# Mixture-of-experts stage in pairs: 64 rooms per expert on two column tiles, eight weight slots, contiguous weights, overflow blocks

## The chip, the cores and the metric

The kernel runs on one core of a Trainium2 chip. The metric is the device time of one execution in microseconds (us), as the median of several runs. Lower is better. PE is TensorE, DVE VectorE, ACT ScalarE, POOL GpSimd and SP SyncE. PE is fed by weight loads (PEld), which put the stationary operand in place.

## The reference

Two blocks of two layers each, all in fp32, on 512 tokens of 1024 values (and 256 context tokens in the first block): attention of several kinds, a convolution, SwiGLU. The change lies in the second block, whose two layers each end with a mixture of experts:

```python
def hierarchical_moe(x, w_coarse, b_coarse, w_fine, b_fine, w_gate, w_up, w_down):
    xt = x.reshape(B * S, D)                       # 512 x 1024
    coarse = (xt @ w_coarse + b_coarse)            # 4 groups, one is chosen
    p_group, g_idx = lax.top_k(softmax(coarse), 1)
    fine = xt @ w_fine + b_fine                    # 8 experts in each group
    top_val, top_idx = lax.top_k(fine_g, TOP_K)    # two experts of that group
    gate = softmax(top_val) * p_group
    ...
    hid = silu(ragged_dot(xs, w_gate, sizes)) * ragged_dot(xs, w_up, sizes)
    ys = ragged_dot(hid, w_down, sizes) * gate
    out = segment_sum(ys, tok)
```

There are 32 experts in a layer. Each has w_gate and w_up of 1024 x 512 and w_down of 512 x 1024, 2 MB each, 6.29 MB in all (201 MB a layer). 512 tokens choose two experts each, so 1024 rooms are filled. With the reference's own inputs the 32 experts of the first such layer get between 4 and 77 tokens, those of the second between 8 and 70. In each layer two experts get more than 64 (77 and 67; 70 and 66), and none more than 128.

## The kernel before

The five engines run the same list of stages (`STAGES`). At the end of each stage every engine waits for the counters of ACT and DVE (`stage_act`, `stage_dve`). The order of weight loads is one queue, SP's; small loads and gathers go through POOL's. The last stages are r0_route, r0_experts, r0_norm, three of a Fourier mixer, and r1_route, r1_experts, r1_norm.

**Routing** (`route`). POOL loads the router's weights, small tables and the gain and bias rows of the coming layer norm, and stores x to a buffer `xs` in HBM. PE makes the logits (L886), DVE the choice, PE the rank of each token in its expert (L893, L896). DVE derives `mo_RK`, the token's room in the expert, and `mo_np`, the number of passes of 128 rooms.

**List building** (`one_pass`, first half). For each expert DVE compares a row of room numbers to `mo_RK`, 4 times 128 columns (L1772), two experts deep. PE multiplies the 128-column result by `mo_F`, which holds token number, target row and gate weight (L906). DVE turns the result into index lists for all experts (L1776 to L1783).

**Experts** (`one_pass`, second half), in a loop over pairs of experts, each expert by itself with 128 rooms, whatever it needs. POOL gathers x rows by an indirect DMA (L1882), PE turns them (L913), ACT copies (L1198). PE makes the gate product in bank 0 and the up product in bank 1 (both L921), ACT takes silu (L1212), DVE multiplies (L1791), PE turns h (L938), ACT copies it (L1216), PE makes y (L950), DVE scales it (L1795) and POOL scatters it to `y` in HBM (L1896). PE's order is: up(e), turn x(e+1), turn h(e), gate(e+1), down(e). So the copy of h has the next gate product to hide behind.

**Weights** come in 6 slots of 16 KB per partition (`MOE_RING_KB`), three per expert. Gate and up arrive in runs of 512 values (2 KB), down in runs of 1024 (4 KB). SP issues a load as soon as the product that read its slot is done (`gu_full`, `y_full`). The first loads of a layer are issued while the stages before still run, as far as their slots are free.

**Further passes** (`more_passes`): every engine loads the number of passes from `mo_npi` and repeats all for the next 128 rooms if it is above one. **After the stage** SP waits for `y_complete` and loads y back, and DVE adds it to x and normalises (`moe_norm`).

Outside these stages a helper records products (L531), transposes (L571) and the mod product, which has two columns of weights (L581). L732 is a product with 64 columns of weights.

Of the kernel before, what the change touches and what calls it, by code (L numbers as in the profile page):

```python
# [21 lines left out]
P = 128  # L22
# [12 lines left out]
NE = 32  # L35
BIG_IDX = 4096.0
NEG = -1e30
DVE_PER_PASS = 8


def constants():
# [41 lines left out]
    c["iota"] = np.tile(np.arange(P, dtype=f), (P, 1))  # L83
    c["tok"] = (np.arange(NT_X)[None] * P + np.arange(P)[:, None]).astype(f)
# [3 lines left out]
def build(nc, A, stop):  # L88

    ctx = ExitStack()  # L90
    with ctx:
# [29 lines left out]
        MOE_RING_KB = RING_KB + [128]  # L121
# [92 lines left out]
        mo_xg, mo_xgT = region(144, 2, D), region(152, KD, P)  # L214
        mo_sg, mo_h, mo_hT, mo_y = region(156, 512), region(158, 512), region(160, 4, P), region(162, 2, D)
        mo_sel, mo_F = region(170, 8, P), region(174, NT_X, NE, 4)
        mo_RK, mo_cnt = region(176, NT_X, NE), region(176.5, 8)
        mo_idxf, mo_gate = region(176.75, 2, NE + 1), region(177.25, NE)
        mo_idx = region(177.5, 2, NE + 1).bitcast(I32)
        mo_np, mo_npi = region(178, 8), region(178.125, 8).bitcast(I32)  # L220
        mo_L, mo_C8 = region(178.25, NT_X, 36), region(179, NT_X, 8)
        mo_m8, mo_ix, mo_ixf = region(179.25, NT_X, 8), region(179.5, NT_X, 8).bitcast(U32), region(179.75, NT_X, 8)
        mo_G, mo_FS, mo_t8 = region(180, NT_X, 4), region(180.25, NT_X, 8), region(180.5, NT_X, 8)
        mo_A1, mo_A2, mo_A = region(180.75, NT_X, NE), region(181.25, NT_X, NE), region(181.75, NT_X, NE)
        mo_s = region(182.25, 16, NT_X)
        mo_wr, mo_bias = region(183, KD, 36), region(184.25, 36)
        mo_before, mo_iota, mo_tok = region(184.5, 2, P), region(185.5, P), region(186, NT_X)
        mo_meta = region(186.25, NE, 4)
        mo_y12 = region(144, 2, NT_X, D)
        rows_moe = Rows(187, 0)  # L230
# [35 lines left out]
        def route_loads(m):  # L266
# [4 lines left out]
                    (mo_tok, A["tok"])]  # L271
# [208 lines left out]
        def more_passes(eng, m, one_pass):  # L480

            eng.wait_ge(stage_dve, STAGES.index(f"r{m}_experts"))
            n = eng.value_load(mo_npi[0:1, 0:1], min_val=1, max_val=NT_X)
            with eng.If(n > 1):
                with eng.Fori(1, n) as p:
                    one_pass(p)

# [4 lines left out]
        def _(pe):  # L492
# [408 lines left out]
            def experts(m):  # L901
                def one_pass(p):
                    for e in range(NE):
                        pe.wait_ge(M(m, "sel_ready"), NE * p + e + 1)
                        for t in range(NT_X):
                            ins = nc.tensor.matmul(psum[:, 7, 4 * e:4 * e + 4], mo_sel[:, 4 * (e % 2) + t],  # L906
                                                   mo_F[:, t, e], start=t == 0, stop=t == NT_X - 1)
                        ins.then_inc(M(m, "sel_used"), 1)

                    def turn_x(xg_n, b):  # L910
                        pe.wait_ge(M(m, f"xg_ready{b}"), xg_n * 16)
                        for k in range(KD):
                            ins = nc.tensor.transpose(flat(2, D)[:, tiles(k)], mo_xg[:, b, tiles(k)], ident)  # L913
                        ins.then_inc(M(m, "xt_full"), 1)

                    def gate_or_value(i, b, part):

                        w = region(MOE_RING_KB[3 * b + part], KD, 512)
                        pe.wait_ge(M(m, f"w_ready{3 * b + part}"), ((NE // 2) * p + i + 1) * 16)
                        for k in range(KD):  # L920
                            ins = nc.tensor.matmul(psum[:, part, :], mo_xgT[:, k], w[:, k],  # L921
                                                   start=k == 0, stop=k == KD - 1)
                        ins.then_inc(M(m, ("g_full", "gu_full")[part]), 1)

                    def gate(i, b):
                        pe.wait_ge(M(m, "xgT_ready"), (NE + 1) * p + i * 2 + b + 1)
                        pe.wait_ge(M(m, "gu_free"), NE * p + i * 2 + b + 1)
                        gate_or_value(i, b, 0)

                    def two_experts(i, last):  # L930

                        for b in range(2):
                            e = NE * p + i * 2 + b
                            gate_or_value(i, b, 1)
                            turn_x((17 * p + i + 2) if b == 1 else (16 * p + i + 1), 1 - b)
                            pe.wait_ge(M(m, "h_ready"), e + 1)
                            for k in range(4):
                                ins = nc.tensor.transpose(psum[:, 4, tiles(k)], mo_h[:, tiles(k)], ident)  # L938
# [1081 lines left out]
```

## Time and profile before

| what | us |
|---|---|
| median of 3 runs | 4754.01 |
| lowest and highest | 4752.91, 4754.54 |
| span of the profiled execution | 4750.9 |
| PE busy in it | 4059.4 |
| DVE busy in it | 1552.0 |
| mean DMA rate over it | 140 GB/s |

The profiled execution's own time is not listed apart from its span; the median lies 3.1 us above the span. Busy time of PE includes waiting inside the pipeline. An fp32 matmul appears as two matmul instructions, each with its weight load. The mean ns of an instruction is longer than the step from one start to the next, as they overlap.

### The profile page before, as it was taken

How to read it: one execution, taken by the hardware profiler on the slowest of the kernel's cores; microseconds unless marked ns; L12 is line 12 of the kernel's file. 1: busy time of each engine (PE TensorE's matmuls, PEld its weight loads, DVE VectorE, ACT ScalarE, POOL GpSimd, SP SyncE). 2: the span in 40 equal slices, each digit the busy share in tenths (PEclk: the TensorE clock that was granted, in tenths of full speed). 3: DMA queues.
4: the chain of work that ended last, by engine and by line, in shares of the span. 5: the costliest groups of instructions: out<-in, count | busy, mean ns of one | idle time of the engine just before them, and what ended most of it. 6: DMA issues, size and time to landing. Idle time of an engine off the chain costs nothing. (4 is left out here: it accounts for less than half of the span.)

```text
span 4750.9 us, 37824 instructions
## 1 busy us (share of the span) xinstructions
PE 4059.4 (85%) x14762; PEld 2478.2 (52%) x14762; DVE 1552.0 (33%) x2822; ACT 797.6 (17%) x1094; POOL 177.9 (4%) x214
## 2 busy tenths in 40 slices
PE   7979889979688876899694979999995979999993
PEld 2457468759424454687573555444442455444441
DVE  1354452254425365422546641000003141000003
ACT  0025122223201041222221201111110101111110
POOL 0000000000000000000000000000100000001000
PEclk9989999989889898999896668999997968999997
DMA  9010213225551200132121025877883125878872
GB/s 328 3 45 1 73 36 103 95 73 178 177 185 44 73 1 14 53 104 90 66 87 58 10 83 181 289 284 281 290 285 145 44 101 190 290 275 293 290 286 89
DMA packets 324213, 664.26 MB, mean 140 GB/s; under 512 B 21784, under 2 KB 93657, under 8 KB 323544
## 3 DMA queue, kind: packets, MB, share of 16 engines
q1 hardware_dynamic: 298240, 622.42, 37.0%
q0 software_dynamic: 25824, 39.84, 2.6%
q8 instruction: 95, 1.56, 0.1%
q14 instruction: 54, 0.44, 0.0%
HBM read 673.61 MB, written 39.94 MB: 150 GB/s over the span
## 5 line engine op out<-in xcount | busy, mean ns | idle before, releaser
L921 PE MATMUL psum<-ring,arena 128*128 128x512 f32 x2048 | 909.2, 597 | 31.6 <-ACT arena L1198 31.6
L921 PEld LDWEIGHTS psum<-ring,arena 128*128 128x128 f32 x2048 | 385.1, 190 | 508.3 <-issue 461.1
L531 PE MATMUL psum<-ring,arena 128*128 128x512 f32 (+1 forms) x1376 | 553.6, 563 | 36.1 <-ACTq L444 16.7
L531 PEld LDWEIGHTS psum<-ring,arena 128*128 128x128 f32 x1376 | 264.4, 194 | 314.3 <-issue 289.6
L612 PE MATMUL psum<-high_rounded,ring_rounded 128*128 128x512 f32 (+1 forms) x1056 | 380.3, 360 | 50.0 <-DVE ring_rounded L1369 49.8
L1795 DVE TENSOR_SCALAR arena<-psum,arena 128x1024 f32<-128x1024 f32 x64 | 82.2, 1284 | 968.9 <-PE psum L950 968.9
L613 PE MATMUL psum<-low_rounded,ring_rounded 128*128 128x512 f32 (+1 forms) x1056 | 376.8, 357 | 0.0
L614 PE MATMUL psum<-high_rounded,ring_rounded 128*128 128x512 f32 (+1 forms) x1056 | 376.7, 357 | 0.0
L1369 DVE TENSOR_TENSOR ring_rounded<-ring,ring_rounded 128x4096 fp32r<-128x4096 f32 (+2 forms) x85 | 248.2, 2920 | 168.8 <-ACT ring_rounded L1065 167.6
L612 PE MATMUL psum<-ring_rounded,high_rounded 128*128 128x512 f32 (+1 forms) x632 | 247.0, 391 | 42.4 <-DVE low_rounded L1369 31.7
L612 PEld LDWEIGHTS psum<-high_rounded,ring_rounded 128*128 128x128 f32 x1056 | 202.0, 191 | 86.6 <-issue 46.7
L613 PE MATMUL psum<-ring_rounded,high_rounded 128*128 128x512 f32 (+1 forms) x632 | 245.2, 388 | 0.0
L614 PE MATMUL psum<-ring_rounded,low_rounded 128*128 128x512 f32 (+1 forms) x632 | 245.1, 388 | 0.0
L1198 ACT ACTIVATE arena<-psum 128x1024 f32<-128x1024 f32 x66 | 67.6, 1025 | 1033.5 <-PE psum L913 1033.5
L571 PE MATMUL psum<-ident,arena 128*128 128x128 f32 x592 | 96.7, 328 | 162.9 <-DVE arena L1330 108.6
L950 PE MATMUL psum<-arena 128*128 128x512 f32 x512 | 225.2, 592 | 2.2 <-ACT arena L1216 2.2
L950 PE MATMUL psum<-ring,arena 128*128 128x512 f32 x512 | 225.0, 592 | 0.0
L614 PEld LDWEIGHTS psum<-high_rounded,ring_rounded 128*128 128x128 f32 x1056 | 202.4, 192 | 27.6
L613 PEld LDWEIGHTS psum<-low_rounded,ring_rounded 128*128 128x128 f32 x1056 | 202.6, 192 | 27.1
L581 PE MATMUL psum<-ring,arena 128*2 128x512 f32 x384 | 169.8, 605 | 48.3 <-ACTq L444 28.7
L1065 ACT ACTIVATE ring_rounded<-ring 128x4096 fp32r<-128x4096 f32 (+2 forms) x85 | 205.6, 2419 | 5.2 <-DVEq L444 2.6
L571 PEld LDWEIGHTS psum<-ident,arena 128*128 128x128 f32 x592 | 86.1, 172 | 179.2 <-DVE arena L1330 78.4
(272 smaller groups left out, 4102.9 us busy)
## 6 DMA issues: line engine op xcount, KB each, us to landing
ring<-in_expert_w_gate SPq DMA_DIRECT2D x64, 2048.0 KB, 9.2
ring<-in_expert_w_up SPq DMA_DIRECT2D x64, 2048.0 KB, 14.0
ring<-in_ffn_w_in SPq DMA_DIRECT2D x66, 1024.0 KB, 7.6
ring<-in_expert_w_down SPq DMA_DIRECT2D x32, 2048.0 KB, 8.3
arena<-in_expert_w_down SPq DMA_DIRECT2D x32, 2048.0 KB, 8.3
ring<-in_ada_w SPq DMA_DIRECT2D x24, 2048.0 KB, 13.5
ring<-in_ffn_w_out SPq DMA_DIRECT2D x15, 2048.0 KB, 7.7
ring<-in_w_in_even SPq DMA_DIRECT2D x5, 2048.0 KB, 7.9
```

What stands on the lines that cost most here:

```text
L531: ins = nc.tensor.matmul(psum[:, b, 0:n], lhs(t, kk), w[:, kk, :], start=kk == 0, stop=kk == k - 1)
L571: ins = nc.tensor.transpose(flat(b, n * P)[:, tiles(k)], src(t, k), ident)
L581: ins = nc.tensor.matmul(psum[0:2, b, :], c_silu[:, k], slot(i)[:, k], start=k == 0, stop=k == KD - 1)
L612: nc.tensor.matmul(out, aH, bH, start=start, stop=False)
L613: nc.tensor.matmul(out, aH, bL, start=False, stop=False)
L614: return nc.tensor.matmul(out, aL, bH, start=False, stop=stop)
L921: ins = nc.tensor.matmul(psum[:, part, :], mo_xgT[:, k], w[:, k], start=k == 0, stop=k == KD - 1)
L950: ins = nc.tensor.matmul(psum[:, 5 + half, :], mo_hT[:, k], w[:, k, half * 512:half * 512 + 512], start=k == 0, stop=k == 3)
L1065: link(nc.scalar.activation(high, full, ACT.Copy), split_high)
L1198: chain(nc.scalar.activation(mo_xgT, flat(2, D).rearrange("p (a c) -> p a c", a=KD), ACT.Copy), M(m, "xgT_ready"))
L1369: link(V.tensor_tensor(low, full, high.bitcast(F32), ALU.subtract), split_low)
L1795: chain(V.tensor_scalar(mo_y[:, b], flat(5, D), mo_gate[:, bass.ds(i * 2 + b, 1)], None, ALU.mult), M(m, "y_ready"))
```

## The change

- **Pairs.** Two experts are computed together, with 64 rooms each (`CAP`). Rooms of the first are rows 0 to 63 of every tile, those of the second rows 64 to 127. A product is a matmul with 64 columns of weights for each expert (`lhs[:, k, half]`), written to partitions 0 to 63 or 64 to 127 of one bank, so each lies on its own column tile of PE. The two alternate: first and second expert for each k.
- **Units and slots.** Weights are laid out anew in HBM before the launch (`expert_parts`): each expert has 6 parts of 128 x 2048 values, half of gate, up or down each. A unit is the same part of both experts, 2 MB in runs of 8 KB, and goes to one of 8 slots. SP issues the next unit's load when the unit that used its slot is done (`w_used`).
- **PE's order** within a pair: four units of gate and up, turn x of the next pair, wait for h and turn it, wait for its copy, two units of down.
- **Wide list building.** 8 chunks of 4 experts; DVE makes a chunk's 1024 columns in one instruction. PE multiplies 64-column pieces, alternating halves of the partitions. Lists of the first two pairs come out after the first chunk.
- **Overflow.** Tokens beyond 64 in an expert go to overflow blocks of 64, at most 16. After pair 1 DVE plans them (`overflow`, some 54 instructions and 4 selections), and PE makes their lists. Two blocks form an iteration of a loop after the last pair. In it POOL gathers x and also the weights, 12 indirect DMAs of 1 MB.
- **Loads.** Gain and bias of the norm move from routing's loads on POOL to SP's queue, ahead of the reload of y.
- The pair loop is written out, no longer a loop of the engine.

```diff
-DVE_PER_PASS = 8
+CAP = 64
+NQ = NE // 2
+NB = 16
+NPARTS = 6
-        MOE_RING_KB = RING_KB + [128]
+        MOE_KB = RING_KB + [104, 120, 136]
+        NSLOT = len(MOE_KB)
-            LOADS[f"r{m}_route"] = route_loads(m) + norm_rows(rows_moe, m, "ln2_2")
-            Y_LOADS[f"r{m}_norm"] = [
+            LOADS[f"r{m}_route"] = route_loads(m)
+            Y_LOADS[f"r{m}_norm"] = norm_rows(rows_moe, m, "ln2_2") + [
...
+        def moe_slot(u):
+            return region(MOE_KB[u % NSLOT], 2, 4, 512)
...
 PE:
+                def choose(c, F, bank, col):
+                    pe.wait_ge(M(m, "sel_ready"), c + 1)
+                    for e in range(4):
+                        lo = CAP * (e % 2)
                         for t in range(NT_X):
+                            ins = nc.tensor.matmul(psum[lo:lo + CAP, bank, col + 4 * (e // 2):col + 4 * (e // 2) + 4],
+                                                   mo_sel[:, c % 2, t, e], F[:, t, 4 * (c % 8) + e],
+                                                   start=t == 0, stop=t == NT_X - 1)
+                    ins.then_inc(M(m, "sel_used"), 1)
+                def unit(r, u, ready, landed, lhs, bank):
+                    pe.wait_ge(M(m, f"{ready}{u % NSLOT}"), landed)
+                    w = moe_slot(u)
+                    for k in range(4):
+                        for i in range(2):
+                            half = slice(CAP * i, CAP * i + CAP)
+                            ins = nc.tensor.matmul(psum[half, bank, :], lhs[:, (4 * r if r in (1, 3) else 0) % KD + k
+                                                                            if r < 4 else k, half], w[:, i, k],
+                                                   start=k == 0 and r not in (1, 3), stop=k == 3 and r not in (0, 2))
+                    ins.then_inc(M(m, "w_used"), 1)
+                def two_experts(g, unit_at, ready, landed, following):
...
+                    for r in range(4):
+                        unit(r, unit_at(r), ready, landed(r), mo_xgT, r // 2)
+                    if following:
+                        following()
+                    pe.wait_ge(M(m, "h_ready"), g + 1)
+                    for k in range(4):
+                        ins = nc.tensor.transpose(psum[:, 4, tiles(k)], mo_h[:, tiles(k)], ident)
+                    ins.then_inc(M(m, "ht_full"), 1)
+                    pe.wait_ge(M(m, "hT_ready"), g + 1)
...
+                    for r in (4, 5):
+                        unit(r, unit_at(r), ready, landed(r), mo_hT, r + 1)
+                def go():
+                    for c in range(8):
+                        choose(c, mo_F, 7 if c else 6, 8 * c)
+                    turn_x(0, 0, 16)
+                    for g in range(NQ):
...
+                        two_experts(g, lambda r: 6 * g + r, "w_ready", lambda r: 16 * ((6 * g + r) // NSLOT + 1), nxt)
+                        if g == 1:
+                            for c in range(4):
+                                choose(8 + c, mo_Fo, 7, 64 + 8 * c)
...
 DVE:
+                def go():
+                    for c in range(8):
+                        choose(c, mo_RK)
+                        if c == 1:
+                            lists(1, 6, 0, 2)
+                    lists(8, 7, 2, NQ)
+                    for g in range(NQ):
+                        two_experts(g, g % 2, mo_gate[:, g:g + 1], 16 * (g // 2) if g >= 2 else None)
+                        if g == 1:
+                            overflow()
...
 POOL:
+                    for b in range(2):
+                        pool.wait_ge(M(m, f"y_stored{b}"), NQ // 2 * 16)
+                    def more(p):
+                        await_count(M(m, "cur_steps"), p * 2)
+                        await_count(M(m, "xt_full"), p + (NQ - 1))
+                        gather(0, mo_cur[:, 0:1])
+                        for r in range(NPARTS):
+                            await_count(M(m, "w_used"), p * NPARTS + (NQ - 2) * NPARTS + r + 1)
+                            for i in range(2):
+                                pool.indirect_dma_start(
+                                    out=region(MOE_KB[r], 2, 2048)[:, i], out_offset=None, in_=moe_rows(m),
...
+                        await_count(M(m, "y_ready"), p + NQ)
+                        scatter(0, mo_cur[:, 1:2])
+                        await_count(M(m, "y_stored0"), (p + NQ // 2) * 16)
...
 SP:
+                for u in range(NQ * NPARTS):
+                    g, r = divmod(u, NPARTS)
+                    if u >= NSLOT:
+                        sp.wait_ge(M(m, "w_used"), u - NSLOT + 1)
...
+                    sp.dma_start(region(MOE_KB[u % NSLOT], 2, 2048),
+                                 A["moe_w"][m, 2 * g:2 * g + 2, r].rearrange("e p n -> p e n")).then_inc(
+                                     M(m, f"w_ready{u % NSLOT}"), 16)
...
+def expert_parts(gate, up, down):
+    gu = [w.reshape(2, NE, 2, 4, P, 512).transpose(0, 1, 2, 4, 3, 5) for w in (gate, up)]
+    dn = down.reshape(2, NE, 4, P, 2, 512).transpose(0, 1, 4, 3, 2, 5)
+    return np.concatenate([*gu, dn], axis=2).reshape(2, NE, NPARTS, P, 2048)
```

## Rows read from the trace of the kernel before

**Rows 1.** The page's busy totals and two of its lines of 40 slices.

```profile
PE 4059.4 (85%) x14762; PEld 2478.2 (52%) x14762; DVE 1552.0 (33%) x2822; ACT 797.6 (17%) x1094; POOL 177.9 (4%) x214
...
PE   7979889979688876899694979999995979999993
...
GB/s 328 3 45 1 73 36 103 95 73 178 177 185 44 73 1 14 53 104 90 66 87 58 10 83 181 289 284 281 290 285 145 44 101 190 290 275 293 290 286 89
```

**Rows 2.** Windows: stretch, then busy us of five engines, PE's clock, DMA share, GB/s.

```profile
core 0: us, PE busy (x) PEld busy (x) DVE busy (x) ACT busy (x) POOL busy (x), PEclk, DMA share, GB/s
20.00:40.00 20.00, 20.00 (x44) 3.78 (x43) 1.36 (x2) 0.00 (x0) 0.00 (x0) 1.00 1.05 387
1760.00:1780.00 20.00, 14.19 (x79) 10.11 (x78) 13.30 (x27) 8.38 (x15) 0.00 (x0) 1.00 0.00 0
2800.00:2870.00 70.00, 60.40 (x283) 60.29 (x283) 40.35 (x189) 0.20 (x1) 0.00 (x0) 0.50 0.08 31
2900.00:3600.00 700.00, 685.85 (x1834) 318.04 (x1833) 60.55 (x61) 86.41 (x106) 60.81 (x60) 1.00 0.78 280
3630.00:3640.00 10.00, 0.00 (x0) 0.00 (x0) 1.24 (x2) 0.00 (x0) 0.00 (x0) 0.50 1.03 424
```

**Rows 3.** Timeline of PE through one expert: start us, us, what, wait before.

```profile
3216.19 1.04 PE L913 MATMUL psum<-ident,arena 128*128 128x128 f32 x8
3217.21 0.66 PE L938 MATMUL psum<-ident,arena 128*128 128x128 f32 x4
3218.34 7.13 PE L921 MATMUL psum<-ring,arena 128*128 128x512 f32 x16 [0.47 <-ACT arena L1198]
3225.31 7.03 PE L950 MATMUL psum<-ring,arena 128*128 128x512 f32 x16
3232.18 7.03 PE L921 MATMUL psum<-ring,arena 128*128 128x512 f32 x16
3239.05 1.04 PE L913 MATMUL psum<-ident,arena 128*128 128x128 f32 x8
```

**Rows 4.** Groups by line from 2800 us on: busy, mean ns, idle before.

```profile
L921 PEld LDWEIGHTS psum<-ring,arena 128*128 128x128 f32 x2048 | 385.1, 190 | 508.3 <-issue 461.1 <-ACT arena L1198 47.2
...
L906 PE MATMUL psum<-arena 128*128 128x4 f32 x512 | 109.5, 354 | 7.8 <-DVE arena L1772 7.8
L906 PEld LDWEIGHTS psum<-arena 128*128 128x128 f32 x512 | 109.4, 333 | 8.0 <-issue 8.0
```

**Rows 5.** Timeline of the first expert stage: its start and its end.

```profile
2814.50 0.23 DVE L1767 COPY arena<-arena 128x128 f32<-128x128 f32 x1 [0.38 <-DVEq L444]
...
2873.39 1.07 POOL L1882 DMA_INDIRECT arena<-xs,arena  x1 [97.28 <-DVE arena L1783]
2874.76 1.02 POOL L1882 DMA_INDIRECT arena<-xs,arena  x1 [0.31 <-issue]
...
2880.94 2.07 PE L921 MATMUL psum<-ring,arena 128*128 128x512 f32 x2 [1.19 <-ACT arena L1198]
...
3607.50 7.13 PE L950 MATMUL psum<-arena 128*128 128x512 f32 x16 [1.10 <-ACT arena L1216]
3614.78 1.28 DVE L1795 TENSOR_SCALAR arena<-psum,arena 128x1024 f32<-128x1024 f32 x1 [9.10 <-PE psum L950]
3616.87 0.99 POOL L1896 DMA_INDIRECT y<-arena  x1 [15.61 <-DVE arena L1795]
3623.98 5.39 SPq L1985 DMA_DIRECT2D arena<-y  x8
```

**Rows 6.** Groups by line: weight loads with 2 and with 64 columns.

```profile
L581 PEld LDWEIGHTS psum<-ring,arena 128*2 128x2 f32 x384 | 33.0, 86 | 183.6 <-issue 183.6
...
L732 PEld LDWEIGHTS psum<-ring,arena 128*64 128x64 f32 x48 | 7.6, 163 | 17.6 <-issue 17.1
```

**Rows 7.** Groups by line: a wide and a small DVE operation.

```profile
L1329 DVE TENSOR_TENSOR arena<-arena 128x1024 f32<-128x1024 f32 x36 | 44.1, 1226 | 1.2
...
L1736 DVE TENSOR_SCALAR arena<-arena 128x32 f32<-128x32 f32 x8 | 2.0, 256 | 0.3
```

**Rows 8.** Timeline of routing in the first expert layer: what PE's logits waited for.

```profile
2780.74 1.47 PE L886 MATMUL psum<-arena 128*128 128x36 f32 x6 [14.20 <-DMA arena<-in_ln_bias]
```

**Rows 9.** DMA issues: count, median us from issue to landing.

```profile
arena<-xs,arena POOLq DMA_INDIRECT x66, 6.1
...
y<-arena POOLq DMA_INDIRECT x64, 6.4
```

More of the change, by code:

```diff
@@ L961, in go, with turn_x @@
-                def go():
-                    one_pass(0)
-                    more_passes(pe, m, one_pass)
+                            ins = nc.tensor.matmul(psum[lo:lo + CAP, bank, col + 4 * (e // 2):col + 4 * (e // 2) + 4],
+                                                   mo_sel[:, c % 2, t, e], F[:, t, 4 * (c % 8) + e],
+                                                   start=t == 0, stop=t == NT_X - 1)
+                    ins.then_inc(M(m, "sel_used"), 1)
+                def turn_x(g, b, landed):
+                    pe.wait_ge(M(m, f"xg_ready{b}"), landed)
+                    pe.wait_ge(M(m, "xgT_ready"), g) if not (isinstance(g, int) and g == 0) else None
+                    for k in range(KD):
+                        ins = nc.tensor.transpose(flat(2, D)[:, tiles(k)], mo_xg[:, b, tiles(k)], ident)
+                    ins.then_inc(M(m, "xt_full"), 1)
@@ L1906, in go, with gather @@
[L1906 to L1909 removed]
+                def gather(b, idx):
+                    pool.indirect_dma_start(
+                        out=mo_xg[:, b], out_offset=None, in_=A[f"xs{m}"][:, :],
+                        in_offset=bass.IndirectOffsetOnAxis(ap=idx, axis=0),
+                        bounds_check=SEQ - 1, oob_is_err=False).then_inc(M(m, f"xg_ready{b}"), 16)
@@ L1956, in expert_weights @@
-                for b in range(2):
-                    for part in range(3):
-                        s = 3 * b + part
-                        if s < 5 and s in last_user:
-                            sp.wait_ge(*chunk_read[last_user[s]])
-                        else:
-                            sp.wait_ge(stage_act, first)
-                            sp.wait_ge(stage_dve, first)
-                        one(0, 0, b, part, wait=False)
-                with sp.Fori(1, NE // 2) as i:
-                    for b in range(2):
-                        for part in range(3):
-                            one(0, i, b, part)
@@ L1981, in expert_weights @@
                 last_user.clear()
                 if f"r{m}_norm" in STAGES:
+                    loads = Y_LOADS[f"r{m}_norm"]
+                    sp.wait_ge(M(m, "over_ready"), 1)
+                    for dst, src in loads[:2]:
+                        sp.dma_start(dst, src).then_inc(sem(f"loads_r{m}_norm"), 16)
                     sp.wait_ge(M(m, "y_complete"), 1)
-                    for dst, src in Y_LOADS[f"r{m}_norm"]:
+                    sp.wait_ge(stage_act, first + 1)
+                    sp.wait_ge(stage_dve, first + 1)
@@ L1985, in expert_weights @@
+                    for dst, src in loads[2:]:
                         sp.dma_start(dst, src).then_inc(sem(f"loads_r{m}_norm"), 16)
@@ L2010 @@
     arrays = {n: np.ascontiguousarray(inputs[n]) for n in _INS}
+    arrays["moe_w"] = expert_parts(*(np.asarray(inputs[f"expert_w_{n}_2"]) for n in ("gate", "up", "down")))
     arrays.update(constants())
```

375 lines of the change are left out of this document (184 added, 191 removed).

## The prediction

> **What bounds the kernel now.** I read the page's busy line and slices first, then the windows of the expert stage, the groups by line, and the timeline of one expert. In the slices the reader is to see two long stretches, one per expert stage, with PE at 9 tenths and some 285 GB/s, and in the rest 0 to 185 GB/s mostly [rows 1]. The windows say which is the bound: in 700 us PE is busy 686 us at clock 1.00, while the DMA engines are busy 0.78 and move 280 GB/s; elsewhere they move 387 and 424 [rows 2]. So PE bounds an expert. Its timeline repeats every 22.85 us: three blocks of 16 matmul instructions at 6.87 us each (starts 3225.31 and 3232.18, so 0.43 us an instruction; an fp32 matmul is two), 1.04 + 0.66 us of transposes, 0.47 us of wait [rows 3]. Ahead of it lies list building: 256 instructions of 4 columns in 54.7 us, 0.214 us each, at clock 0.50, with as many weight loads as busy [rows 2, 4]. From the end of routing (2814.3, just before the copy of L1767) to the reload of y (3624.0) one layer's stage takes 810 us [rows 5]; the second takes the same within 1 us. Both are 1620 of 4750.9 us, and only they, and the routing ahead, are touched. The sum is made against this span; the median of the runs lies 3.1 us above it.
>
> **The matmuls.** A pair needs 6 units of 8 fp32 matmuls, 16 instructions each: as many instructions as two experts have now, and every one still streams 512 columns. All gain hangs on whether the two 64-column tiles run at the same time. No row of before has two column tiles side by side; L732 has 64-column weights, but alone. Bounds: serial, a unit costs 6.87 us; at once, 3.43. I take the second: weight loads already hide behind matmuls (190 ns beneath 430), and 64 columns load no slower (163 ns; 2 columns 86) [rows 4, 6]. Per pair there are also transposes of x and h, 1.04 + 0.66, and a new bare wait: the next gate product no longer stands between turning h and using it. The last expert shows that form, 1.10 us [rows 5]. So PE per pair is 6 x 3.43 + 2.8 = 23.4 us (serial 44.0), against 2 x 22.85 = 45.7.
>
> On the Trainium skill: "TensorE: Matmul & The Clock Gate", Part 3, measures 2.38x for three column tiles at once, which would make a unit some 3.4 us here; the same part says that a weight load overlaps running matmuls only when the row groups differ. Column tiles share their row group. This case's loads of full row height do hide [rows 3, 4], so for a single tile the trace disagrees with that rule.
>
> **The weights.** A pair moves 2 x 6.29 = 12.58 MB of weights and about 0.5 MB of gathered and scattered rows (1024 rows x 4 KB, both ways, over 16 pairs), 13.1 MB. Ceilings: 387 GB/s with 2 KB runs, 424 in the stretch with the 4 KB rows of y [rows 2]. So 30.9 to 33.9 us a pair; the 8 KB runs are beyond either row, and I take 404 GB/s, 32.4 us a pair, 5.4 a unit. That exceeds PE's 23.4: **the stage turns from PE-bound to DMA-bound.** "DMA: Bandwidth & Descriptors", Bandwidth, in the Trainium skill gives 425 GB/s for 16 MB; by it a unit would be 5.1 us.
>
> **The start.** Wide list building makes 8 selections (1.23 us each for 1024 elements on DVE [rows 7]; the second one on is hidden behind PE) and again 256 small matmul instructions. Their weights have 64 columns, not 128. Bounds 0.107 (half the load) and 0.214 us; I take 0.12, as the loads' rows scale with columns: 31 us (27 to 55). Plus 1.5 for the first selection, transposes and copy of x 3.5: first weight matmul 36 us after routing, where now it is 66.6 (2880.94 - 2814.3) [rows 5]. The gather is hidden, as the first two pairs' lists come out after chunk 0. Routing loses 8 small DVE operations (1.5 us) and its wait for the 512 KB rows of ln_gain and ln_bias, the last to land now (2780.74) [rows 8]; the small tables would land some 4 us sooner. 5.5 us saved.
>
> **The stream.** 8 of 96 units are loaded ahead (3 of them, 16 us, hidden under list building). The other 88 flow from the first freed slot, 5 us in: 88 x 5.4 = 475 us.
>
> **The overflow plan.** It stands in DVE's program between pairs 1 and 2, and PE's four selections wait for it; behind PE waits pair 2. I count some 49 small operations of 0.26 us and 5 wide ones of 0.6 to 1.2: 18 us [rows 7]. Then 4 selections with 128 instructions, 14 to 27 us. PE leaves the weights for 35 to 47 us, take 41. DMA covers it only until 8 slots are full: pair 1 ends some 48 us in, slots fill by 72, the next is freed near 93. So 20 us of idle DMA (15 to 30). In a PE-bound stage all 41 would count.
>
> **The overflow loop.** The reference's router gives at most 77 and 70 tokens to an expert, and over 64 to two experts in each layer: 2 blocks, one iteration a layer, where now no second pass runs. Nothing covers it, since POOL first waits for the last pair's scatter. Loop entry 3 us; 12 indirect loads, issued every 1.3 us, so DMA sets it: 12.8 MB in 32 us (if they landed one by one at the 6.1 us of a small gather, 73) [rows 5, 9]; first issue and latency 5; last unit 4; y 1.3 and 0.8 to the scatter, 1.0 + 6.4 for it: 53.5 us.
>
> **Edits at nothing.** Half as many gathers and scatters, and POOL no longer waits for a store before the next gather: hidden now and then, since POOL idles 20 us per expert for y (15.6 before the last scatter [rows 5]). DVE instead waits for the scatter of two pairs ago, over 60 us old. The loads of ln_gain and ln_bias move to SP's queue behind the last weight issue and ahead of its wait for y: 1 MB, 2.6 us, beside the last pair; without that cover it would be 2.6 us a layer. The pair loop is written out 16 times instead of looped: more code to fetch, in a stage where PE waits for weights anyway.
>
> **Sum, one layer.** 36 + 5 + 475 + 20 + last unit 4 + y and scatter 8.7 (as 3614.8 to 3624 now) + 53.5 = 602 us, against 810. Less 5.5 in routing: 213.5 us saved, 427 in both. 4754 - 427 = **4327 us**.
>
> **Rivals.**
> *Tiles take turns (the slower side).* Each fp32 matmul's two instructions share a tile, and nothing of before shows overlap. Pair 44.0 us, PE-bound, so the plan's 41 us count in full: 36 + 704 + 41 + 8.7 + 65 (overflow with PE's 6.87 per unit) = 855; with routing's 5.5 off, 39 more than now per layer, 4832 us. It decides once a pair costs above some 41.6 us. Chance 0.11.
> *Half overlap.* Only the second instruction of one tile runs beside the first of the other, three steps of 0.43 for two matmuls: 30.9 + 2.8 = 33.7 us a pair, just above DMA. 36 + 539 + 41 + 8.7 + 53.5 = 678; 4479 us. Chance 0.13.
> *Bare weight loads.* Four loads of 0.14 us per pair of matmuls beside four steps of 0.43: 24 x 2.28 = 54.7 + 2.8 a pair, 1071 us a layer, 5265 us. Chance 0.02. This is what the skill's rule on row groups (TensorE page above) would bring if it held between column tiles.
> *Half clock.* PE waits a third of the time in my forecast, and list building runs at 0.50 though 86% busy. At 0.50 a pair takes 45 us and the layer about 870: 4865 us. Against it, a stretch with PE 71% busy holds 1.00, and so does the one with two weight columns [rows 2]. Chance 0.03.
> *The weights don't flow faster.* If 8 KB runs stay at 387 and the loop's indirect loads land one by one: 496 + 94 in place of 475 + 53.5 is 62 us a layer, 4450 us. Part of the forecast's spread.
>
> **How the numbers follow.** DMA-bound as forecast, 0.71; its own range 4265 to 4400 (424 GB/s and 27 us of lists at one end; 387, 55 and a slower loop at the other, not all at once). With half overlap it makes 0.84 faster. To hold 8 in 10 the range reaches from 4255 to 4500. The bound between change and no change is 0.2%, about 10 us, what a measurement of this kernel can tell: faster 0.84, same 0.01, slower 0.15.
>
> **What would show it.** In the trace after: two matmuls of one k starting within tens of ns; 16 instructions of a unit in 3.4 us; PE idle waiting on weight DMAs for most of the stage; DMA share near 1 at 390 to 424 GB/s but for one gap after pair 1; first weight matmul 36 us after routing; some 55 us of overflow behind pair 15, bound by its indirect loads; clock 1.00 beside PE near 70% busy. Wrong if units take 6.9 us, if the clock reads 0.50 in the stream, if the plan's gap exceeds 60 us, or if more than one overflow iteration runs.

## The result and the profile after

| | us |
|---|---|
| before, median | 4754.27 (4752.91 to 4759.91) |
| after, median | 4247.85 (4246.38 to 4252.75) |
| ratio | 0.8935, 95% interval 0.8924 to 0.8945 |
| span of the profiled execution after | 4244.6 |

The change makes the kernel 506 us faster, 10.7%. I had forecast 427 us, and the time lies 7 us below the low end of my range. The turn from PE-bound to DMA-bound came as forecast; the start of the stage, the rate of the stream and the overflow loop with its entry were priced too high.

The page of the kernel after, busy totals and two lines of slices, beside [rows 1]:

```profile
PE 3373.9 (79%) x14834; PEld 2035.5 (48%) x14834; DVE 1499.0 (35%) x2652; ACT 690.4 (16%) x972; POOL 140.1 (3%) x174
...
PE   8879899986988877778988866967877478697772
...
GB/s 347 24 50 1 42 40 63 97 112 72 159 150 282 36 47 62 1 15 60 100 94 89 57 110 2 13 223 362 420 421 421 301 45 93 336 371 421 421 361 179
```

Where before the two expert stages read PE 9 and 285 GB/s, they now read PE 7 or 8 in most slices and 420 GB/s. PE lost 685 us of busy time with nearly as many instructions (14762 and 14834): the same matmuls now lie two beside each other.

Windows of the kernel after, beside [rows 2] (columns as there): the same stretch at the kernel's start, list building, the stream, and two pieces of the pause for the overflow plan.

```profile
20.00:40.00 20.00, 19.79 (x40) 3.68 (x41) 1.36 (x2) 0.00 (x0) 0.00 (x0) 1.00 1.05 387
2817.00:2833.00 16.00, 15.02 (x229) 14.91 (x228) 9.27 (x17) 0.00 (x0) 2.28 (x2) 0.50 0.97 401
3050.00:3250.00 200.00, 150.74 (x676) 50.31 (x678) 11.86 (x12) 13.74 (x19) 12.14 (x12) 0.97 1.01 421
2910.00:2920.00 10.00, 10.00 (x64) 6.66 (x64) 1.23 (x7) 0.00 (x0) 0.00 (x0) 0.66 0.12 17
2900.00:2910.00 10.00, 5.82 (x97) 5.82 (x98) 7.34 (x15) 0.00 (x0) 0.00 (x0) 0.50 0.50 206
```

In the stream the DMA share is 1.01 at 421 GB/s, and PE is 75% busy at clock 0.97. The stage has turned from PE-bound to DMA-bound. The old 2 KB streams elsewhere still run at 387.

PE's timeline in that stretch, beside [rows 3]:

```profile
3105.00 3.65 PE L947 MATMUL psum<-arena 128*64 128x512 f32 x16 [1.39 <-DMA arena<-in_moe_w]
3109.88 3.65 PE L947 MATMUL psum<-arena 128*64 128x512 f32 x16 [1.24 <-DMA arena<-in_moe_w]
3116.86 9.07 PE L947 MATMUL psum<-ring,arena 128*64 128x512 f32 x32 [3.32 <-DMA ring<-in_moe_w]
3125.86 1.09 PE L937 MATMUL psum<-ident,arena 128*128 128x128 f32 x8
3126.82 0.66 PE L963 MATMUL psum<-ident,arena 128*128 128x128 f32 x4
3128.75 7.11 PE L947 MATMUL psum<-ring,arena 128*64 128x512 f32 x32 [1.28 <-ACT arena L1231]
```

A unit is 16 instructions in 3.65 us. Two units in a row take 7.11, so one adds 3.46, where 8 steps of 0.43 make 3.43: 16 instructions, two at a time, where a single tile took 6.87 [rows 3]. Ahead of most units PE waits for the weights.

Groups by line of the kernel after, from 2800 us on, beside [rows 4] (busy, mean ns, idle before):

```profile
L947 PE MATMUL psum<-ring,arena 128*64 128x512 f32 x2080 | 489.4, 620 | 126.9 <-DMA ring<-in_moe_w 77.0 <-ACT arena L1231 31.8 <-DMA ring<-in_moe_w,arena 15.7
...
L947 PEld LDWEIGHTS psum<-ring,arena 128*64 128x64 f32 x2080 | 152.4, 142 | 442.1 <-issue 288.4 <-DMA ring<-in_moe_w 91.4 <-ACT arena L1231 38.0
...
L928 PE MATMUL psum<-arena 128*64 128x4 f32 x768 | 48.0, 250 | 47.1 <-DVE arena L1781 47.1
L928 PEld LDWEIGHTS psum<-arena 128*64 128x64 f32 x768 | 47.6, 221 | 49.3 <-DVE arena L1781 44.1 <-issue 5.2
```

768 list instructions make 48.0 us of PE, 0.063 each; before, 512 made 109.5, 0.214 each [rows 4].

Timeline of the kernel after from routing to the reload of y, beside [rows 5, 8]:

```profile
2781.19 9.14 PE L906 MATMUL psum<-arena 128*128 128x36 f32 x42 [9.04 <-DMA arena<-in_wpos]
...
2813.45 2.48 DVE L1781 TENSOR_TENSOR arena<-arena 128x1024 f32<-128x1024 f32 x2 [0.21 <-DVEq L456]
...
2814.82 4.16 PE L928 MATMUL psum<-arena 128*64 128x4 f32 x64 [2.49 <-DVE arena L1781]
...
2835.13 13.37 PE L947 MATMUL psum<-ring,arena 128*64 128x512 f32 x54 [1.20 <-ACT arena L1222]
...
2904.18 7.64 PE L928 MATMUL psum<-arena 128*64 128x4 f32 x125 [19.98 <-DVE arena L1781]
...
3318.77 3.65 PE L947 MATMUL psum<-arena 128*64 128x512 f32 x16 [0.24 <-DMA arena<-in_moe_w]
...
3324.59 0.97 POOL L1971 DMA_INDIRECT y<-arena  x1 [29.34 <-DVE arena L1869]
3329.56 1.04 POOL L1965 DMA_INDIRECT arena<-xs,arena  x1 [3.99 <-issue]
...
3345.14 0.99 POOL L1997 DMA_INDIRECT arena<-in_moe_w,arena  x1 [0.30 <-issue]
...
3364.72 3.65 PE L947 MATMUL psum<-arena 128*64 128x512 f32 x16 [0.39 <-DMA arena<-in_moe_w,arena]
...
3370.89 1.01 POOL L1971 DMA_INDIRECT y<-arena  x1 [24.76 <-issue]
3373.75 3.72 SPq L2066 DMA_DIRECT2D arena<-y  x8
```

From the end of routing, just ahead of L1781 at 2813.45, to the reload of y the stage now takes 560.4 us, against 810 [rows 5]. The second layer repeats it: its plan wait and its reload lie 808.1 and 808.7 us behind those of the first. In routing PE's wait for loads ends on a small table (9.04 us) and no longer on the 512 KB bias (14.20 [rows 8]).

The books close: 2 x (810 - 560.4) = 499 us, 2 x 6.4 us in routing (5.2 of the wait, the rest small DVE work), less 5.6 us by which the unchanged part ahead of the first routing ends later in this profile. That is some 506, and the spans differ by 4750.9 - 4244.6 = 506.3.

### The profile page after: what moved, and what is told of

It reads as the page before. It is cut to its first block and busy times, and to the rows that moved or that the text cites. A ratio compares the mean times of both kernels' runs of the same rounds, so it can differ in the third digit from the quotient of the medians.

```text
span 4244.6 us, 36470 instructions
## 1 busy us (share of the span) xinstructions
PE 3373.9 (79%) x14834; PEld 2035.5 (48%) x14834; DVE 1499.0 (35%) x2652; ACT 690.4 (16%) x972; POOL 140.1 (3%) x174
## 5 line engine op out<-in xcount | busy, mean ns | idle before, releaser
L947 PE MATMUL psum<-ring,arena 128*64 128x512 f32 x2080 | 489.4, 620 | 126.9 <-DMA ring<-in_moe_w 77.0
L551 PEld LDWEIGHTS psum<-ring,arena 128*128 128x128 f32 x1376 | 264.4, 194 | 314.4 <-issue 289.7
L947 PEld LDWEIGHTS psum<-ring,arena 128*64 128x64 f32 x2080 | 152.4, 142 | 442.1 <-issue 288.4
L947 PE MATMUL psum<-arena 128*64 128x512 f32 x1184 | 271.2, 605 | 55.0 <-DMA arena<-in_moe_w 45.1
L1865 DVE TENSOR_TENSOR arena<-psum,arena 128x512 f32<-128x512 f32 x34 | 23.5, 692 | 632.2 <-PE psum L947 632.2
L947 PEld LDWEIGHTS psum<-arena 128*64 128x64 f32 x1184 | 89.0, 139 | 229.7 <-issue 137.4
L1405 DVE TENSOR_TENSOR arena<-psum,arena 128x512 f32<-128x512 f32 (+1 forms) x66 | 39.8, 603 | 339.2 <-ACT arena L1074 338.9
## 6 DMA issues: line engine op xcount, KB each, us to landing
ring<-in_moe_w SPq DMA_DIRECT2D x120, 2048.0 KB, 33.9
arena<-in_moe_w SPq DMA_DIRECT2D x72, 2048.0 KB, 33.9
```

The costliest lines, as they stand in the source:

```text
L551: ins = nc.tensor.matmul(psum[:, b, 0:n], lhs(t, kk), w[:, kk, :], start=kk == 0, stop=kk == k - 1)
L947: ins = nc.tensor.matmul(psum[half, bank, :], lhs[:, (4 * r if r in (1, 3) else 0) % KD + k if r < 4 else k, half], w[:, i, k], start=k == ...
L1405: link(V.tensor_tensor(ffn_hT[:, j, 0:n_tok], psum[:, b, 0:n_tok], ffn_sg[:, j % 2, 0:n_tok], ALU.mult), free, g)
L1865: chain(V.tensor_tensor(mo_h, psum[:, 1, :], mo_sg, ALU.mult), M(m, "h_ready"))
```

## The experiments

All runs are compared with the kernel after, 4247.85 us, and the ratio is to before. "Stage" is the first expert stage in that run's profile, from the first L928 to the reload of y (558.9 us in the kernel after), so that it holds nothing of what lies ahead. The medians were taken in three rounds, and before itself read 4754.91 in that of runs of 2 KB, blocks of 8, plan after pair 9 and no loop, 4758.94 in that of blocks of 16, list order, six slots and the split plan, and 4753.94 in that of the last two, against 4754.27 beside the kernel after. Differences of medians between rounds can be off by some 5 us; the stage column is the closer measure.

| run | median us (range) | ratio, 95% | stage, against after |
|---|---|---|---|
| tiles in blocks of 8 instructions | 4279.03 (4274.35 to 4282.83) | 0.8999 [0.8984, 0.9014] | +12.8 |
| tiles in blocks of 16 | 4524.57 (4517.95 to 4526.98) | 0.9505 [0.9489, 0.9521] | +136.6 |
| list order 0, 2, 1, 3 | 4269.03 (4262.15 to 4271.33) | 0.8968 [0.8953, 0.8983] | +8.3 |
| runs of 2 KB | 4317.29 (4308.43 to 4318.75) | 0.9081 [0.9066, 0.9096] | +33.2 |
| runs of 4 KB | 4271.31 (4265.24 to 4272.96) | 0.8979 [0.8964, 0.8994] | +11.3 |
| six slots | 4270.44 (4267.19 to 4274.57) | 0.8974 [0.8959, 0.8989] | +10.3 |
| plan after pair 9 | 4223.91 (4221.70 to 4229.06) | 0.8882 [0.8867, 0.8897] | -12.0 |
| plan 9, selections 10 | 4222.68 (4220.50 to 4224.96) | 0.8876 [0.8861, 0.8891] | -14.2 |
| the same, loop as 17th pair | 4199.31 (4193.12 to 4200.27) | 0.8826 [0.8811, 0.8841] | -25.6 |
| no overflow loop | 4161.14 (4152.73 to 4162.80) | 0.8746 [0.8731, 0.8760] | -46.0 |

### Do the two tiles need to alternate?

```diff
-                    for k in range(4):
-                        for i in range(2):
+                    for i in range(2):
+                        for k in range(4):
```

> The changed kernel with one edit: within a unit all four k of the first expert come before all four k of the second, so the column tile changes once per 8 matmul instructions and not after every two. The instructions, weights and waits are the same. Theory (the pair is fast because neighbouring matmuls lie on different column tiles and run at once): a unit goes from 3.65 us to nearly 6.9 us, a pair to some 44 us, the stage becomes PE-bound with DMA near 290 GB/s; 16 pairs of 44 instead of a stream of 480 us, some 225 to 260 us more per layer, 4700 to 4770 us. Rival (64-column matmuls are cheaper by themselves, whatever their neighbour): a unit stays at 3.65 us and the time within 10 us of 4248.

Measured 4279.03, between the two. One unit in PE's timeline of that run:

```profile
3164.14 5.42 PE L947 MATMUL psum<-arena 128*64 128x512 f32 x16 [0.33 <-DMA arena<-in_moe_w]
```

A lone unit takes 12 steps of 0.43, not 8 and not 16. With eight instructions for one tile ahead of eight for the other, the second tile starts after four of the first. Both theories fall: the tiles don't need strict alternation, nor is any order as good. So I formed a third, that PE starts matmuls for the idle tile up to about four ahead of program order, and asked with longer blocks (two units at a time, first all of tile 0, then all of tile 1):

```diff
+                    for i in range(2):
+                        half = slice(CAP * i, CAP * i + CAP)
+                        for r in (r0, r0 + 1):
+                            w = moe_slot(unit_at(r))
+                            for k in range(4):
+                                ins = nc.tensor.matmul(psum[half, (bank0, bank1)[r - r0], :],
...
-                    for r in range(4):
-                        unit(r, unit_at(r), ready, landed(r), mo_xgT, r // 2)
+                    for r in (0, 2):
+                        two_units(r, unit_at, ready, landed, mo_xgT, r // 2, r // 2)
```

> Two units at a time, first all 16 instructions of the first expert's tile, then the 16 of the second's. Theory (PE starts matmuls of the other tile only about 4 fp32 matmuls ahead of program order): 28 steps of 0.43 us for two units, 12.0 us, a pair 36 + 2.8 = 39 us, above the 31.1 that the DMA engines need; the stage becomes PE-bound, some 170 us a layer longer, 4590 us. Rivals: no look-ahead at all, 13.7 us for two units, pair 44 us, 4750 us; unlimited look-ahead, 4250 to 4280 us.

Measured 4524.57, 136.6 us a layer more in the profile where 170 were expected. PE's timeline of that run. The first lines are a block of tile 0 (weights of its first unit in ring, of its second in arena) and the start of tile 1's; the rest is a switch from tile 1 (weights in arena) back to tile 0 of the next two units (in ring):

```profile
3185.20 3.65 PE L961 MATMUL psum<-ring,arena 128*64 128x512 f32 x8 [1.28 <-ACT arena L1246]
3188.68 2.31 PE L961 MATMUL psum<-arena 128*64 128x512 f32 x5
3190.40 0.64 PE L961 MATMUL psum<-ring,arena 128*64 128x512 f32 x1
...
3194.75 11.86 PE L961 MATMUL psum<-arena 128*64 128x512 f32 x35
3206.02 0.64 PE L961 MATMUL psum<-ring,arena 128*64 128x512 f32 x1
3206.45 0.59 PE L961 MATMUL psum<-arena 128*64 128x512 f32 x1
3206.50 0.59 PE L961 MATMUL psum<-ring,arena 128*64 128x512 f32 x1
3206.88 0.59 PE L961 MATMUL psum<-arena 128*64 128x512 f32 x1
3206.93 0.59 PE L961 MATMUL psum<-ring,arena 128*64 128x512 f32 x1
3207.31 0.59 PE L961 MATMUL psum<-arena 128*64 128x512 f32 x1
3207.36 10.95 PE L961 MATMUL psum<-ring,arena 128*64 128x512 f32 x29
```

Names alternate for four steps: the last four of one tile beside the first four of the other. Tile 1 starts 5.20 us after tile 0, 12 steps, though 16 of tile 0 stand ahead of it. The single instructions show it, starting 0.05 us apart, while each tile by itself steps by 0.43. The overlap comes at the switch back too, which my expectation left out, and from 3190.40 to 3206.02 lie three blocks of 5.2 us. So a block of 16 takes 12 steps, six blocks a pair 31 us, and with some 5 us of transposes, waits and block ends the pair takes the 35.9 us that its repeats show (3182.30, 3218.24, 3254.18). The look-ahead of four instructions is shown; the expected size missed by the second switch. The blocks of 8 fit too: where nothing waits for weights, a pair takes 26.0 us there, against 23.6 after, and 1.7 of the 2.4 are the four steps by which the tile that began later ends later.

A pair of 26.0 us still lies below the 31.1 us of its loads, and yet the stage with blocks of 8 is 12.8 us longer. The trace has it where the stream covers nothing: the first slot is freed 7.2 us after the first weight matmul in place of 5.3; the pause for the plan leaves the DMA engines idle for 19.6 us in place of 14.7 (37 and 8 GB/s from 2910 to 2930, 394 in the next 10 us); the last gate and up unit takes 5.42 us in place of 3.65; the last two units take 8.97 in place of 7.54; and 49.2 us lie between the last two scatters in place of 46.3.

On the Trainium skill: "TensorE: Matmul & The Clock Gate", Part 3, The mechanism, says "MATMULs are pc-monotone in start AND end". The starts of this run disagree: the new block's first instruction starts at 3206.02 and three of the other tile's, ahead of it in the program, start later. The measurement decides for starts; the profile models ends, so nothing here speaks on those.

### The lists: the same overlap

```diff
-                    for e in range(4):
+                    for e in (0, 2, 1, 3):
```

> List building in the order expert 0, 2, 1, 3 in place of 0, 1, 2, 3, so that two experts' instructions on one column tile stand in a row before the other tile's. Theory (the lists are quick because the two tiles work at once, with a look-ahead of about 4 instructions): a chunk of 32 instructions goes from 2.0 to about 3 us, the 256 instructions from 17 to about 25 us, and the kernel is 10 to 16 us slower over two layers. Rival (weight loads of 64 columns are cheap by themselves): no change, 4248 us within 4.

Measured 4269.03, the theory's direction and a little beyond its 16 us. The last six chunks of that run's list building, where the kernel after has 12.07 us for the same 192:

```profile
2825.04 16.24 PE L928 MATMUL psum<-arena 128*64 128x4 f32 x192 [0.18 <-DVE arena L1781]
```

That is 0.085 us an instruction against 0.063. In the trace, instructions on one tile step by 0.107 us in both runs, exactly half of the 0.214 of 128 columns [rows 4]. In the kernel after each step starts two; in this run, with 16 instructions for a tile in a row, four steps start two, then eight start one, and so on: 12 steps for 16 instructions in place of 8. So the lists' speed has two halves: a load of half the columns, and two instructions a step. With both a chunk of 32 would need 16 x 0.107 = 1.7 us, and takes 2.0, since DVE's next selection waits for it. Of the 21 us, 16.6 are the two stages (8.3 each); the rest is no more than the 4.7 us by which before, too, was slower in that round.

### What sets the stream's rate

```diff
-                    sp.dma_start(region(MOE_KB[u % NSLOT], 2, 2048),
+                    sp.dma_start(region(MOE_KB[u % NSLOT], 8, 512),
```

> The changed kernel with the weights of the 96 streamed units laid out in HBM so that each load has runs of 2 KB instead of 8 KB; the overflow loop keeps its own copy with 8 KB. Same bytes, slots and waits. Theory (the run length raised the DMA rate from the 387 GB/s of before to 421): the stream falls back to 387 to 392 GB/s, a unit takes 5.6 instead of 5.19 us, 88 of them 37 us more per layer, 4315 to 4325 us. Rival (the rate of before was that of a stream which DMA did not have to itself, and 8 slots in a steady queue give 421 whatever the runs): no more than 5 us from 4248.

> The weights in runs of 4 KB in place of 8 KB, from a copy laid out so in HBM. With 2 KB the stream ran at 387 GB/s, with 8 KB at 421. Theory (the rate is set by a fixed cost per run): 1 / rate is linear in 1 / run length, so 4 KB gives some 409 GB/s and 4271 us. Rival (the rate has a ceiling of some 421 GB/s that 4 KB already reach, as the reload of y with its 4 KB rows at 424 suggests): 4248 us.

Measured 4317.29 and 4271.31, both as the theory of a fixed cost per run had it. The stream's window in the two runs, 2 KB first (columns as above, the last one GB/s):

```profile
3050.00:3250.00 200.00, 145.58 (x634) 48.18 (x632) 10.56 (x11) 13.31 (x18) 10.12 (x10) 0.94 1.05 387
```

```profile
3050.00:3250.00 200.00, 150.03 (x664) 49.41 (x660) 11.86 (x12) 13.90 (x19) 12.15 (x12) 0.97 1.03 409
```

387, 409 and 421 GB/s for 2, 4 and 8 KB. The inverses, 2.584, 2.445 and 2.375 ps a byte, fall by 0.139 and then 0.070: half as much for each doubling, so a fixed cost per run and no ceiling within reach. It is 0.57 ns a run (0.139 x 4096 ps), and without it the rate would be 434 GB/s, an extrapolation. "DMA: Bandwidth & Descriptors", Where 436 GB/s comes from, in the Trainium skill has 435 GB/s as the ports' ceiling; the three rates point there. By the rates alone the 457 us of a stream would be 40 and 13 us longer; the stage grew by 33.2 and 11.3, as a slower stream also rests less in the pause: by windows of 5 us it is idle there for some 10 us with 2 KB and 12 with 4 KB, in place of 14.7. One row stays outside this: the reload of y, in 4 KB rows, read 424 [rows 2] where the weights in 4 KB runs read 409, and no run shows why.

### How many slots

```diff
-        MOE_KB = RING_KB + [104, 120, 136]
+        MOE_KB = RING_KB + [104]
```

> Six weight slots in place of eight. Theory: two units fewer are loaded ahead of the stage, 2 x 5.19 = 10.4 us a layer, and the pause for the overflow plan is covered by two units fewer, another 10.4 us: 21 a layer, 42 in all, 4290 us. Rival (the buffers fill no sooner than the pause ends, or the loads ahead were hidden by list building anyway): 10 a layer, 4269 us.

Measured 4270.44, 10.3 us a layer: the rival. Only the two units less that are loaded ahead count (2 x 5.19). The pause costs no more, as the windows of that run show beside 206 and 17 GB/s of the kernel after:

```profile
2900.00:2910.00 10.00, 3.44 (x58) 3.45 (x59) 7.81 (x26) 0.00 (x0) 0.00 (x0) 0.50 0.72 301
2910.00:2920.00 10.00, 10.00 (x90) 7.54 (x91) 2.71 (x9) 0.00 (x0) 0.00 (x0) 0.54 0.01 2
```

In both, the DMA engines run dry some 20 us after PE stops. What covers a pause is what is in flight then, and after pair 1 PE has not yet eaten its lead: with eight slots, units already landed fill the others, and landed units cover nothing for the DMA engines.

### The pause for the plan

First plan and selections moved from pair 1 to pair 9, on DVE and PE; then the selections alone one pair further.

```diff
-                        if g == 1:
+                        if g == 9:
```

> The changed kernel with the overflow plan after pair 9 instead of pair 1, on PE and on DVE. Theory (PE's 27 us away from the weights cost 20 us of idle DMA only because the slots were still full from the loads made ahead; once the stream has caught up, all 8 slots wait to be filled, and 8 x 5.19 = 41 us of loads cover the pause): about 20 us less per layer, 4205 to 4212 us, and no gap in the DMA rate. Rival (the pause costs the same wherever it stands, since PE's work is only delayed): 4248 us.

> DVE makes the overflow plan after pair 9, PE's four selections stand after pair 10. Theory: in the DMA-bound stretch PE goes on with pair 10 while DVE plans, only the selections (some 9 us) hold PE, and the loads in flight cover most of that: 22 us of idle DMA a layer vanish, 4204 us. Rival (DVE is itself needed by pair 10, and the wait is only renamed): the same as the plan moved whole to pair 9, 4224 us.

Measured 4223.91 and 4222.68, slower than both theories had it (4205 to 4212, and 4204). Late in the stage PE has no lead, all slots are in flight (the median load takes 33.9 us from issue to landing in the kernel after, seven times the 5 us of its own bytes), and the pause is covered but for its tail, some 4 us by the windows below. Windows of the run with the plan whole at pair 9:

```profile
3140.00:3150.00 10.00, 3.46 (x58) 3.46 (x60) 7.81 (x26) 0.00 (x0) 0.00 (x0) 0.50 1.01 422
3150.00:3160.00 10.00, 10.00 (x92) 7.65 (x93) 2.71 (x9) 0.00 (x0) 0.00 (x0) 0.58 0.72 301
3160.00:3170.00 10.00, 10.00 (x49) 6.03 (x44) 0.00 (x0) 0.60 (x1) 0.00 (x0) 1.00 0.92 365
```

The same stretch with the selections one pair later:

```profile
3100.00:3150.00 50.00, 41.23 (x184) 13.86 (x180) 18.44 (x58) 3.84 (x5) 2.62 (x2) 0.95 1.01 421
3150.00:3160.00 10.00, 7.83 (x131) 7.61 (x133) 5.97 (x7) 0.00 (x0) 2.35 (x2) 0.64 1.01 419
3160.00:3170.00 10.00, 10.00 (x42) 6.17 (x40) 1.01 (x6) 0.60 (x1) 0.00 (x0) 0.85 1.02 419
```

Now no dip is left: DVE's 17 us of planning pass beside PE's work, and PE waits 2.71 us for the first selection, where it waited 19.98. From the first freed slot on the DMA engines never rest, and that is worth 14.2 us a layer, not the 22 I expected. So of the 21.6 us by which the kernel after's stream is longer than 88 x 5.19, the pause is 14.7 (5.1 in the window at 206 GB/s, 9.6 in that at 17), and 7 are the ramp at both ends, which this run keeps. Of the 14.7, moving the plan gets back 12.0 and splitting it 2.2 more in the profiles; the ranges of these two runs overlap. The time is the rival's 4224, but its reason, a wait that is only renamed, is not in the trace: the dip is gone, and there was less to win than the 22 us that I had counted.

### The overflow loop

The loop taken out; tokens beyond 64 in an expert are left out of the result, and y is filled in early:

```diff
-                    more_passes(pe, m, more)
-                    more_passes(act, m, more)
-                    more_passes(dve, m, more)
-                    more_passes(pool, m, more)
```

> The changed kernel without the overflow loop: the tokens beyond 64 of an expert are left out (the plan is still made), and y is filled with x once, early and hidden, so that unwritten rows hold numbers. It prices the loop. Theory (nothing covers the loop, and it is bound by its 12.6 MB of indirect loads): from the scatter of pair 15 to the end the loop takes 44 to 49 us per layer, so 4150 to 4162 us. Rival (its loads land while the last pair ends, so it is half hidden): 4195 us or more.

Measured 4161.14, inside the theory's range: 86.7 us less in two layers by the medians, 43 each. The stage is 46.0 us shorter, which is the 46.3 us between the last two scatters of the kernel after (3324.59 and 3370.89). Whether the early fill of y or the rounds make the difference between 43 and 46 is open.

Then, on top of the split plan, its first iteration as a seventeenth pair. POOL gathers its x one pair ahead and issues the weights once slots are free:

```diff
-                    for b in range(2):
-                        pool.wait_ge(M(m, f"y_stored{b}"), NQ // 2 * 16)
...
+                        else:
+                            for r in range(NPARTS):
+                                pool.wait_ge(M(m, "w_used"), max(93, 89 + r))
+                                weights(r)
```

> As the run with the plan split (plan after pair 9, selections after pair 10), and the first iteration of the overflow loop is written out as a seventeenth pair: its x rows are gathered one pair ahead, and its 12 weight loads are issued as soon as a slot is free, without a wait for the last pair's scatter. Theory (the loop's 44 us are loading time with nothing beside it, 33 us of it weights): the weights follow the last unit of pair 15 in the DMA engines without a gap, and the wait for the scatter, the loop's entry, the gather and the first latency (some 14 to 18 us a layer) vanish, 4190 us from 4222.7, between 4180 and 4200. Rival (the issue of 12 loads by POOL, 1.3 us each, and their free slots set the time): 4205 to 4220.

Measured 4199.31, 23.4 us less than the split plan alone and inside the expected 4180 to 4200, at its slow end. POOL's timeline of that run:

```profile
3300.69 1.01 POOL L1987 DMA_INDIRECT ring<-in_moe_w,arena  x1 [15.01 <-PE psum L947]
...
3314.95 0.99 POOL L1987 DMA_INDIRECT arena<-in_moe_w,arena  x1 [0.30 <-issue]
3320.37 1.02 POOL L1980 DMA_INDIRECT y<-arena  x1 [4.43 <-DVE arena L1873]
3347.45 1.00 POOL L1980 DMA_INDIRECT y<-arena  x1 [26.06 <-DVE arena L1873]
```

All 12 loads are issued ahead of pair 15's scatter. The two scatters now lie 27 us apart, where 46.3 lay in the kernel after (3324.59 and 3370.89). Part of that went to pair 15 itself, whose scatter comes 35.7 us behind that of pair 14 (30.3 after). This is the fastest version that computes everything, 0.8826 of before.

## Why the prediction was wrong in size, and what of its mechanism held

Terms of one layer, in us, forecast beside measured in the kernel after:

| term | forecast | measured |
|---|---|---|
| first weight matmul after routing | 36 | 21.7 |
| first freed slot | 5 | 5.3 |
| 88 units | 475 | 457 |
| idle DMA | 20 | 21.6 |
| last unit | 4 | 3.65 |
| y, scatter, loop entry | 8.7 + 3 | 7.1 |
| rest of the loop | 50.5 | 44.2 |
| sum | 602 | 560.5 |

**The turn to DMA-bound held.** Units take 3.43 us on PE, PE is 75% busy, the clock reads 0.97, DMA share 1.01. Of the rivals, none came: tiles taking turns would have shown 6.87 a unit; half overlap's 12 steps for 16 instructions come only when the order invites them, in the run with blocks of 16; bare weight loads would have made a unit 9.1 us (24 x 2.28 over six units); half clock appears only in list building, for a few us behind the pause and at the loop's start (0.50 from 3332 to 3340); and the 8 KB runs did flow faster. The prediction also read some 3.4 us for a unit out of the 2.38x for three column tiles in the Trainium skill ("TensorE: Matmul & The Clock Gate", Part 3). That factor, taken over to two tiles in proportion, would give 1.59x and 4.3 us, an estimate; the trace shows 3.43.

**The start, 14 us too dear.** I gave a list instruction 0.12 us, between 0.107 by the columns of its weight load and 0.214; it took 0.063, and 256 of them make the 14 us. A step does take the 0.107, but an instruction takes half of one: the pieces alternate between the same two tiles as the units, and two share a step. I used the overlap in one part of the change and forgot it in the other. The run with the other list order shows it.

**The rate, 18 us too dear.** I took 404 GB/s, midway between 387 and 424, for runs longer than either row's. A longer run has no reason to lie in the middle. The runs with 2 and 4 KB show what I left out: the rate rises with the length of the run, from 387 over 409 to 421. The row at 424 [rows 2] lies close to 421 by luck, as the weights in 4 KB runs reach only 409.

**The loop and its entry, 11 us too dear.** Its loads take 33.7 us from first issue to last landing, near the forecast (1.3 an issue, 32 to load). But I added 5 for first issue and latency as if all of it came on top, where 3 did, and twice 6.4 for a scatter by the median of all [rows 9], which is that of scatters amid a stream. Behind pair 15 and at the end nothing else moves, and the reload of y is issued 2.9 us after the start of the last scatter, where I had 1.0 + 6.4. Without the loop, too, 2.7 (3328.25 and 3330.95).

**The pause, right sum by two errors.** I expected 20 us of idle DMA from the plan alone and PE off the weights for 41; it was off them for 27.4, and the idle is 14.7. The 7 us of ramps, which I had not listed, fill the gap. DVE's plan took 17.3 us from its first operation to the first selection (forecast 18), the selections 8.0 us and not 14 to 27, again for the overlap. Nor had I a price for the clock: the first unit behind the pause takes 6.1 us at 0.50, and the load that restarts the stream waits for its slot.

**Routing** gave 6.4 us a layer (5.5 forecast), the wait for the small tables as expected.

**The end of the range** took 27 us as the least for the lists, and the overlap lies below that (16). With the measured start and rate the sum is 4327 - 2 x 32.3 = 4262, still inside the range from 4255; the loop and its entry, 2 x 11 us and with bounds only to the slow side, carry it out.

**Open:** the 5.6 us ahead of the first routing. 3.6 of it appears where a 0.9 MB load of POOL's runs beside a fourth early weight unit and lands later. That was not tried, and in the runs above the start of the stage moves by up to 10 us between kernels that are alike up to there.

## What to carry to other kernels

When a product is split over column tiles, let the tiles alternate in program order, for small list products as well as for large ones, and price both by steps and not by instructions. Once a stage is bound by its stream, the length of the runs and what stands alone behind the stream (a loop that waits for the last store before it loads) are what is left; pauses on the compute engine cost only what the loads in flight, not the filled slots, leave uncovered. So a plan that nobody needs early belongs where no landed lead is left, with the selection that needs it a pair behind.

## What was unexpected in the hardware

- TensorE started matmuls of an idle column tile four instructions ahead of program order, at both ends of a block (blocks of 16 in 12 steps of 0.43 us).
- The run length worked as a fixed 0.57 ns a run over all DMA engines: 387, 409, 421 GB/s at 2, 4, 8 KB.
- Behind the pause PE starts at clock 0.50: the window from 2900 reads 0.50 and the next 0.66, and a unit there takes some 6 us in place of 3.65. A pause costs PE more than its own length, and here the stream too: all loads had landed by some 2906, and the next is issued at 2918.04, when this unit has freed its slot.
- List instructions with 64-column weights step by 0.107 us at clock 0.50, beside 0.214 with 128 columns: half.
